# Sample attention of a hybrid decoder step: one 32-partition score block and values as the stationary operand

## What was changed

The sample scores of all four heads are written to partitions 0 to 31, in two banks (6 and 7), one 256-column half for each head, with the heads in the outer loop. The softmax works on 32 partitions by 4 heads. Its probabilities are turned by eight transposes of 32 partitions into `b_pt`, in which a column is a sample token. For the values the operands trade places: the cached values, 128x128 at a time, are stationary, and 4 columns of `b_pt` move, so that the result has channels on the partitions. It lies in bank 6 as the gate needs it, and the copy to `b_o` and the two last transposes are gone. A batch's values are spread in eight pieces over the gate unit behind it, and the last batch's come after the last unit. The helpers `exps` and `maxima`, used for the prompt before, now serve the samples too.

```diff
--- before.py
+++ after.py
@@ -229,10 +229,10 @@
                 a_mx = sb(c, "a_mx", [P, 2, MH])
                 a_sm = sb(c, "a_sm", [P, 2, MH])
                 b_kv = sb(c, "b_kv", [P, 2, 2 * D])
-                b_p = sb(c, "b_p", [P, NM])
-                b_o = sb(c, "b_o", [P, MD])
-                b_mx = sb(c, "b_mx", [P, 1])
-                b_sm = sb(c, "b_sm", [P, 1])
+                b_p = sb(c, "b_p", [ST, MH, NM])
+                b_pt = sb(c, "b_pt", [P, NT, ST])
+                b_mx = sb(c, "b_mx", [ST, MH])
+                b_sm = sb(c, "b_sm", [ST, MH])
                 b_g = sb(c, "b_g", [P, NT, ST])
 
             o_mh1 = sb(cx, "o_mh1", [P, 2, NT, P], F32R)
@@ -316,7 +316,6 @@
 
         b_q_ready, b_used, b_m, b_e, b_n, b_t, b_te = (sem("b_q_ready"), sem("b_used"), sem("b_m"), sem("b_e"),
                                                        sem("b_n"), sem("b_t"), sem("b_te"))
-        b_out, b_ot = sem("b_out"), sem("b_ot")
 
 
         out_banks = ((3, 4, 5, 6), ((0, 1), (2, 3), (4, 5)), (0, 1, 2, 3))
@@ -886,11 +885,11 @@
                 if b == 0:
                     pe.wait_ge(b_q_ready, 1)
                 pe.wait_ge(b_in[b % 2], 16 * (b // 2 + 1))
-                for d in range(2):
-                    for h in range(MH):
+                for h in range(MH):
+                    for d in range(2):
                         i = 2 * h + d
-                        last = mm(bank[h * ST:(h + 1) * ST, 6, 0:NM], b_q[:, i, b * ST:(b + 1) * ST],
-                                  b_kv[:, b % 2, i * NM:(i + 1) * NM], start=(b == 0 and d == 0),
+                        last = mm(bank[0:ST, 6 + h // 2, (h % 2) * NM:(h % 2 + 1) * NM], b_q[:, i, b * ST:(b + 1) * ST],
+                                  b_kv[:, b % 2, i * NM:(i + 1) * NM], start=(b == 0 and d == 0 and h % 2 == 0),
                                   stop=(b == NB - 1 and d == 1), skip_group_check=True)
                 last.then_inc(b_used, 1)
 
@@ -909,18 +908,17 @@
             attend(NC - 1)
             pe.wait_ge(a_od, NC)
 
-            def sample_values(b):
+            def sample_values(b, i):
 
                 n = NB + b
-                pe.wait_ge(b_in[n % 2], 16 * (n // 2 + 1))
+                if i == 0:
+                    pe.wait_ge(b_in[n % 2], 16 * (n // 2 + 1))
                 for m in range(2):
-                    for h in range(MH):
-                        last = mm(bank[h * ST:(h + 1) * ST, 6, 0:MD], b_q[:, m * MH + h, b * ST:(b + 1) * ST],
-                                  b_kv[:, n % 2, m * D + h * MD:m * D + (h + 1) * MD], start=(b == 0 and m == 0),
-                                  stop=(b == NB - 1 and m == 1), skip_group_check=True)
-                last.then_inc(b_used, 1)
-
-            batch_at = {(k, 12): k - 1 for k in range(1, NT - 2)} | {(6, 4): 5, (6, 20): 6, (7, 12): 7}
+                    last = mm(bank[:, 6, i * ST + b * DS:i * ST + (b + 1) * DS],
+                              b_kv[:, n % 2, m * D + i * P:m * D + (i + 1) * P],
+                              b_pt[:, 2 * (i // 2) + m, b * DS:(b + 1) * DS], start=(m == 0), stop=(m == 1))
+                if i == NT - 1:
+                    last.then_inc(b_used, 1)
 
             for k in range(NT):
                 def bank_free(c):
@@ -928,19 +926,18 @@
                         pe.wait_ge(gate_used, 6 * NT + 3 * (k - 2) + c + 1)
 
                 def beside(i):
-                    if (k, i) in batch_at:
-                        sample_values(batch_at[k, i])
+                    if k and i % 3 == 2:
+                        sample_values(k - 1, i // 3)
                 project_unit(J_XG + k, U_XG + k, bank_free, beside)
                 if k == 0:
                     pe.wait_ge(b_n, 1)
-                    for m in range(2):
-                        last = nc.tensor.transpose(bank[:, 7, m * P:(m + 1) * P], b_p[:, m * P:(m + 1) * P], ident[:])
+                    for i in range(NT):
+                        last = nc.tensor.transpose(bank[:, 7, i * ST:(i + 1) * ST],
+                                                   b_p[:, i // 2, (i % 2) * P:(i % 2 + 1) * P], ident[0:ST, 0:ST])
                     last.then_inc(b_t, 1)
                     pe.wait_ge(b_te, 1)
-            pe.wait_ge(b_out, 1)
-            for d in range(2):
-                last = nc.tensor.transpose(bank[:, 7, d * P:(d + 1) * P], b_o[:, d * P:(d + 1) * P], ident[:])
-            last.then_inc(b_ot, 1)
+            for i in range(NT):
+                sample_values(NB - 1, i)
             end_phase(pe, "X")
             out_project(2, U_OXA)
             end_phase(pe, "O2")
@@ -1229,7 +1226,7 @@
                     act.wait_ge(a_o, t)
                 fn(a_pt[:].rearrange("p (a b) i -> p a (b i)", a=2), bank[:, 2:4, :], ACT.Copy).then_inc(a_te, 1)
             act.wait_ge(b_m, 1)
-            fn(b_p[:], bank[:, 6, 0:NM], ACT.Exp, scale=MD ** -0.5, bias=b_mx[:, 0:1], accum_out=b_sm[:, 0:1]).then_inc(b_e, 1)
+            exps(lambda h: bank[0:ST, 6 + h // 2, (h % 2) * NM:(h % 2 + 1) * NM], b_mx, b_sm, b_p, b_e)
             for k in range(NT):
                 if k:
                     act.wait_ge(gate_mixed, 2 * NT + k)
@@ -1237,8 +1234,7 @@
                 hi_units(U_XG + k + 5)
                 if k == 0:
                     act.wait_ge(b_t, 1)
-                    fn(b_q[:].rearrange("p t (b j) -> p t b j", j=ST + DS)[:, :, :, 0:DS],
-                       bank[:, 7, 0:NT * ST].rearrange("p (t b j) -> p t b j", b=NB, j=DS), ACT.Copy).then_inc(b_te, 1)
+                    fn(b_pt[:].rearrange("p a b -> p (a b)"), bank[:, 7, 0:NT * ST], ACT.Copy).then_inc(b_te, 1)
             end_phase(act, "X")
             act.wait_ge(stored, 96)
             out_steps(2, U_OXA)
@@ -1664,25 +1660,19 @@
                 own.settle()
                 tt_(a_p, a_p, a_sm[:, t % 2, :].unsqueeze(2).to_broadcast([P, MH, NM]), ALU.mult).then_inc(a_n, 1)
             dve.wait_ge(b_used, NB)
-            own.did(nc.vector.tensor_reduce(b_mx[:], bank[:, 6, 0:NM], AX.X, ALU.max))
-            own.settle()
-            ts_(b_mx[:], b_mx[:], -(MD ** -0.5), None, ALU.mult).then_inc(b_m, 1)
+            maxima(b_mx[:], bank[0:ST, 6:8, :], b_m)
             attn_out(NC - 1)
             dve.wait_ge(b_e, 1)
             own.did(nc.vector.reciprocal(b_sm[:], b_sm[:]))
             own.settle()
-            ts_(b_p[:], b_p[:], b_sm[:, 0:1], None, ALU.mult).then_inc(b_n, 1)
+            tt_(b_p[:], b_p[:], b_sm[:].unsqueeze(2).to_broadcast([ST, MH, NM]), ALU.mult).then_inc(b_n, 1)
             for k in range(NT):
-                if k == NT - 1:
-                    dve.wait_ge(b_used, 2 * NB)
-                    copy(b_o[:], bank[:, 6, 0:MD]).then_inc(b_out, 1)
                 gate_thirds(J_XG + k, 2 * NT + k, a_row, b_g[:, k, :])
                 stt(mix[:, k, 0:SEQ], mix[:, k, 0:SEQ], 0.5, a_row[:, 0:SEQ], ALU.mult, ALU.mult).then_inc(gate_mixed, 1)
-            dve.wait_ge(b_ot, 1)
+            dve.wait_ge(b_used, 2 * NB)
             own.settle()
-            for d in range(2):
-                own.did(stt(mix[:, d::2, SEQ:T], bank[:, 7, d * P:(d + 1) * P].rearrange("p (h i) -> p h i", h=MH), 0.5,
-                            b_g[:, d::2, :], ALU.mult, ALU.mult))
+            own.did(stt(mix[:, :, SEQ:T], bank[:, 6, 0:NT * ST].rearrange("p (t i) -> p t i", i=ST), 0.5, b_g[:],
+                        ALU.mult, ALU.mult))
             end_phase(dve, "X")
             out_steps(2, U_OXA)
             end_phase(dve, "O2")
```

## What the kernel has to compute

```python
q = xa_q.reshape(bsz, seqlen, MEM_HEADS, MEM_HEAD_DIM)              # samples: 8 x 4 x 4 x 256
s = jnp.einsum('blhd,bmhd->bhlm', q, mem_k.astype(f32)) * (MEM_HEAD_DIM ** -0.5)
pr = jax.nn.softmax(s, axis=-1)
o = jnp.einsum('bhlm,bmhd->blhd', pr, mem_v.astype(f32)).reshape(bsz, seqlen, D_XA)
xa_out = o * jax.nn.silu(xa_gate)
```

## Where the time went without the edit

| what | value |
|---|---|
| runs | 1302.13, 1302.2, 1303.92 us; median 1302.2 us |
| profiled execution | 1303.92 us, its span 1302.1 us |
| PE / PEld busy | 1213.4 us (93%) / 1079.8 us (83%) |
| DVE / ACT / POOL busy | 659.3 / 408.1 / 342.4 us |
| granted clock of TensorE, whole span | 0.965 |
| chain that ended last | PE 83%, DVE 8%, ACT 3%, POOL 2%, issue 2% |
| attention stage, 977 to 1086 us | PE busy 89.07 us, granted clock 0.95 |
| gate units beside sample values, 1094 to 1166 us | PE busy 72.00 of 72.00 us, granted clock 1.00 |
| end of phase X | the last two transposes start on PE at 1178.33 us, VectorE's last two operations for the samples at 1180.79 us |

### One profiled run, no edit

The page is one execution under the profiler, slowest core; times in us unless marked ns, Lnnn a source line. Parts: engine busy times, 40 slices in busy tenths (PEclk is TensorE's granted clock), DMA queues, the critical chain, the costliest instruction groups (busy, mean ns, idle before and its releaser), DMA issues.

```text
span 1302.1 us, 17100 instructions
## 1 busy us (share of the span) xinstructions
PE 1213.4 (93%) x7205; PEld 1079.8 (83%) x7205; DVE 659.3 (51%) x872; ACT 408.1 (31%) x619; POOL 342.4 (26%) x180
## 2 busy tenths in 40 slices
PE   7999999798999997999999989999997879998994
PEld 7889999586799996888899978789996768996772
DVE  5655666546357777799623344641002332124388
ACT  6456554433123333122233331212213221122220
POOL 2112111102032212354256560203120001121157
PEclk9999999998999997899999998999998999998997
DMA  7111110324131111112232233423101231333233
GB/s 269 37 37 60 51 37 18 109 78 139 59 100 42 40 33 38 66 66 82 114 114 98 97 136 115 137 88 148 49 17 65 98 114 49 144 134 138 71 132 137
DMA packets 37452, 115.76 MB, mean 89 GB/s; under 512 B 5232, under 2 KB 7168, under 8 KB 34816
## 3 DMA queue, kind: packets, MB, share of 16 engines
q1 hardware_dynamic: 22832, 83.34, 18.2%
q10 hardware_dynamic: 14544, 31.33, 7.1%
HBM read 92.39 MB, written 22.27 MB: 88 GB/s over the span
## 4 chain that ended last, share of the span: by engine, by line
PE 83%; DVE 8%; ACT 3%; POOL 2%; issue 2%; SPq 1%; DMA 1%; DVEq 0%; ACTq 0%
PE bank L569 22%; PE bank L570 21%; PE bank L571 21%; PE bank L879 2%; PE bank L902 2%; PE bank L682 2%; PE bank L784 1%; PE bank L791 1%; PE bank L778 1%; PE bank L749 1%; DVE c_y L1277 1%; PE bank L732 1%; DMA wraw<-in_w_stream 1%; DVE o_ml L1323 1%; PE bank L751 1%
## 5 line engine op out<-in xcount | busy, mean ns | idle before, releaser
L497 POOL TENSOR_TENSOR wlo<-wraw,whi 128x1024 fp32r<-128x1024 f32 x87 | 226.1, 2605 | 863.1 <-ACT whi L961 862.6
L569 PE MATMUL bank<-xh,whi 128*128 128x352 f32 x1248 | 406.9, 326 | 12.3 <-DVE wlo L1304 8.6
L570 PE MATMUL bank<-xl,whi 128*128 128x352 f32 x1248 | 401.0, 321 | 0.0
L571 PE MATMUL bank<-xh,wlo 128*128 128x352 f32 x1248 | 400.7, 321 | 0.0
L569 PEld LDWEIGHTS bank<-xh,whi 128*128 128x128 f32 x1248 | 234.9, 188 | 18.6 <-DVE wlo L1304 8.6
L570 PEld LDWEIGHTS bank<-xl,whi 128*128 128x128 f32 x1248 | 235.3, 189 | 0.9
L571 PEld LDWEIGHTS bank<-xh,wlo 128*128 128x128 f32 x1248 | 234.7, 188 | 0.0
L569 PE MATMUL bank<-whi,o_mh 128*128 128x512 f32 x384 | 157.4, 410 | 23.3 <-DVE o_ml L1320 12.7
L570 PE MATMUL bank<-wlo,o_mh 128*128 128x512 f32 x384 | 155.4, 405 | 0.0
L571 PE MATMUL bank<-whi,o_ml 128*128 128x512 f32 x384 | 154.9, 403 | 0.0
L569 PEld LDWEIGHTS bank<-whi,o_mh 128*128 128x128 f32 x384 | 75.0, 195 | 45.0 <-issue 14.0
(11 more groups left out here) (253 smaller groups left out, 1610.8 us busy)
## 6 DMA issues: line engine op xcount, KB each, us to landing
wraw<-in_w_stream SPq DMA_DIRECT2D x92, 512.0 KB, 4.1
partial<-o_part ACTq DMA_DIRECT2D x40, 256.0 KB, 2.0
b_kv<-in_cache_k SPq DMA_DIRECT2D x8, 1024.0 KB, 4.8
b_kv<-in_cache_v SPq DMA_DIRECT2D x8, 1024.0 KB, 4.7
o_part<-partial ACTq DMA_DIRECT2D x24, 256.0 KB, 3.3
mix<-in_xT SPq DMA_DIRECT2D x8, 528.0 KB, 7.8
o_part<-in_x_tok ACTq DMA_DIRECT2D x16, 256.0 KB, 3.2
wraw<-in_h0T SPq DMA_DIRECT2D x8, 512.0 KB, 3.5
```

Of the source, the lines that this page charges most:

```text
L497: nc.gpsimd.tensor_tensor(wlo[:, n % SLOTS, :], wraw[:, n % RAW, :], whi[:, n % SLOTS, :].bitcast(F32), ALU.subtract).then_inc(lo_done, 1)
L569: mm(out, lh, rh, start=first, stop=False)
L570: mm(out, lh, rl, start=False, stop=False)
L571: return mm(out, ll, rh, start=False, stop=last)
```

## Forecast, written ahead of the run

TensorE was taken to bound both stages the change touches. The terms summed as 1302 + 7 (scores) + 16 (values) + 1 (last batch) - 2 (clock) = 1324 us, range 1315 to 1331 us, slower 0.95.

## Timing with the edit

Change in run time: +1.6%.

The changed kernel takes 1323.84 us (the median; its runs lie between 1320.76 and 1325.74 us) beside 1302.16 us for the kernel before in the same comparison: a ratio of 1.0163, with a 95% interval of 1.014 to 1.0185. It is slower by 1.6%, 21.7 us.

A forecast was written before the change was run, and what follows sets the result against it.

The forecast's parts named there:

- The values beside the gate units: Sample values beside the gate units' products: seven batches at 0.11 us a pass cost 24.6 us, 16 us over today.
- The strongest case against a loss: Value loads hide behind neighbouring products, longer scores fill only waiting and keep the clock up: 1301 us; faster 0.02, same 0.03.
- The scores: Attention stage: sample scores take 2.65 us more a batch, partly hidden in waits for the probabilities; together about 7 us.
- The clock: Attention stage: as the first wait shrinks, the half-speed stretch behind it may go, about 2 us back.
- The last batch behind the last unit: After the last product: the last batch's values, 3.5 us, run mostly beside VectorE's 3 us tail; 1 us more.
- Softmax and the later cache releases: Longer softmax lies beside the first gate unit; later releases delay weight loads, which have units of slack; no cost.

## Afterwards

### Why the prediction was right

The kernel was predicted at 1324 us, slower, and measured 1323.84 us, 1.6% slower. The main cause is the sample values: with the cached values as the stationary operand they are 256 passes, each with a 128x128 weight load in front, instead of 128 passes of a packed form. The values alone, put into the kernel before, made it slower by a ratio of 1.0125 (1.0107 to 1.0144), 16 of the 22 us; the new scores alone gave 1.0007 (0.9998 to 1.0016). The two ratios together make 1.3%, beside 1.63% (1.4 to 1.85%) for the whole change. The intervals meet; what the remaining 0.3% would be is not settled. Of the 6.0 us between the profiled executions of the changed kernel and of the one with the new values alone, 2.6 us lie ahead of the attention, where both are the same, 1.9 us in the attention stage, and 1.0 us at the end of the phase, where the clock was lower in the changed kernel's.

That the sum met the median to 0.2 us is partly luck. By the profiled executions the change costs 19.1 us, not 21.7 us, and the terms below missed by up to 3.5 us.

**The values beside the gate units (predicted +16 us).** Measured +15.46 us in stretches in which PE has no gap. The step was to take 0.11 us a pass from other passes of the old trace with loads of 128 columns, which cost 0.12 us whether they had 1 moving column or 128. In a row the passes took 0.113 us, and four of them between products 0.44 us. With loads of 32 columns instead of 128 a pass took 0.036 us where nothing lay between the passes, which shows that there the width of the load sets the pace. The strongest case against a loss, that the loads hide entirely behind neighbouring products, did not come. Between products, narrow loads helped little: the kernel with them took 1318.88 us, and its seven gate units were only 2.0 us shorter, because by the starts of the instructions a change between the two widths cost about 0.1 us each way. The Trainium skill, "TensorE: Matmul & The Clock Gate", section "LDWEIGHTS (loading the stationary operand)", says that a load's time grows with its columns, P / 1.2 ns for P columns; an estimate from that is 107 ns for 128 and 27 ns for 32. The traces agree in kind, with 113 and 36 ns from pass to pass.

**The scores (predicted +7 us before the clock).** The step was that the longer scores fill waits and cost only what exceeds them. Four heads in four quarters of the array took 1.07 us a batch; on one quarter they take 3.64 us, 3.4 times as much, as forecast from the prompt's scores (3.72 us). PE's extra work of 20.5 us (29.1 - 8.6) fell for the larger part into waits for the prompt's probabilities: 2.57 us wholly into the first one, and in the other seven tiles 10.78 us became 11.62 us, 5.9 us in sum. The step was right; 7 us was a little high.

**The clock (predicted -2 us).** The step was that a shorter first wait takes away the half-speed stretch behind it. The sign was right and the size too small. Behind the first wait of 5.32 us the kernel before ran the turn of the prompt's probabilities and the second tile's scores at about half speed, 7.56 us for what takes 4.71 us; these 2.85 us came back. The last tile's values fell from 5.47 to 3.84 us, another 1.63 us, which the prediction did not have. Together 4.5 us. So the attention stage grew by only 1.45 us (97.29 to 98.74 us) and not by 5 us, its granted clock rising from 0.95 to 1.00. That the first wait was the cause of the stretch behind it was shown from the other side: 2.7 us of useless passes in the first wait of the kernel before made it faster, 1300.66 us beside 1302.64 us (ratio 0.998, 0.9969 to 0.9991), with the second tile's scores at 3.62 us. The same page of the Trainium skill, section "What's actually happening", has the throttled clock as the default, released by activity; by that rule, shorter waits keep the clock up, and the trace of this stage agrees, with 1.00 where 0.95 was.

**The last batch behind the last unit (predicted +1 us).** Measured +2.39 us: the end of the phase takes 7.52 us instead of 5.13 us. With six of the eight pieces of the last batch left out it takes 5.13 us again. The mis-sized term is the length of this row of passes: 3.5 us were forecast, for 32 passes at full clock. The row has 36, because the last group of the batch before also comes behind the last product, and it took 5.14 us, with a granted clock of 0.77 over it. In the kernel with the values alone the 36 passes took 4.13 us at a clock of 0.97, and the end of the phase 6.53 us: +1.4 us, near the forecast. The other 1.0 us went with the lower clock. This term was 1.4 us too small and the attention stage (scores and clock together) 3.5 us too large; the two partly cancel.

**Softmax and the later cache releases (predicted no cost).** The first gate unit with the turn of the samples' probabilities took 13.48 us, and 13.49 us before. PE had no gap in the seven gate units behind it (105.39 us busy of 105.39 us), so no weight unit came late.

### What to carry to other kernels

Before the small operand is made the moving one, count the loads: here a pass with 4 moving columns and a 128x128 load cost 0.113 us, about as much as one with 128 moving columns (0.12 us). Packing four heads into four quarters of the array with wide moving operands was the cheaper form: 8.6 us of PE's time for the sample values, and 32.8 us in the new form. Extra passes on the busiest engine cost little where they fill its waits (20.5 us of them cost about 2 us at most here), and can even give time back where a wait had lowered the clock; in a stretch without gaps they are paid in full (15.46 us). If many short passes can't be avoided, spread them among long ones: put together, they were followed by a lowered clock behind five of seven batches, and the kernel took 1332.1 us.

### What was unexpected of the hardware

- The granted clock fell while PE's records showed no gap: 32 passes of 4 columns in a row (4.09 us) were followed by 6.5 us at a mean of 0.56, and the kernel took 1332.1 us instead of 1323.84 us (ratios to the kernel before 1.0211 and 1.0163). The same passes in groups of four between products kept the clock at 1.00 through 105 us. Busy time alone does not tell whether the clock stays up. It happened behind five of seven batches, with and without transfers beside them; what decides between them was not tried.
- Going from products with 128-column loads to passes with 32-column loads and back cost about 0.1 us each way, because the load did not run beneath the pass before it. Groups of four such passes took 0.41 us among the products, and groups with full 128-column loads 0.44 us, though in a row of 36 a pass with a narrow load takes a third of the time of a wide one (0.036 and 0.113 us). The packed values of the kernel before met the same, with 0.22 us of idle time of the load queue on entering a batch. The width of the load and the number of output partitions changed together in these passes, so which of the two it is stays open.
- Waits of 1.66 us in every tile, which look harmless, went with a slow last tile: 5.47 us for its values in the kernel before, 5.37 us with only the first wait shortened, 3.84 us with the first shortened and all the others filled. How the clock depends on them in detail is not settled by these runs.
